# The order of the first weight slabs and of the norm rows in the DMA queue of a decoder step

## The edit

The order of loads in SyncE's stream changes. Slabs 2 and 3, whose places are memory of the sampled row's attention, are issued once the sampled row is summed (`s_sum`) and four small stores out of that memory have ended. Only then comes the wait for the last attention head (`a_pv`), and behind it slabs 0 and 1. The residual rows `xo` and the norm's rows `lnp` are issued once TensorE has made the first own scores (`sc_ps`, step 9), ahead of slab 4, and no longer after the recurrence's output is ready (`y_ready`). `lnp` is placed directly behind `xo`, so that both lie over `kx` and `vx`.

```diff
     r2c = ExitStack()
     xo = sb(r2c, "xo", [NR, D])
+    lnp = sb(r2c, "lnp", [NR, 2, D])
     z = sb(r2c, "z", [NC, D])
     x1 = sb(r2c, "x1", [NC, D])
-    lnp = sb(r2c, "lnp", [NR, 2, D])
...
         sp.wait_ge(sdec_y, 1)
         sp.dma_start(a["swkv_out"], swk[:, :, :]).then_inc(att_left, 16)
-        sp.wait_ge(a_pv, H)
         sp.wait_ge(s_sum, 1)
         sp.wait_ge(att_left, 64)
...
-        for l in range(RAW + 1):
+        for l in (2, RAW):
             slab(l)
-
-        sp.wait_ge(xt_ready, 2 * STEPS)
-        slab(RAW + 1)
-
-        sp.wait_ge(state_ready, NB)
-        sp.wait_ge(y_ready, 1)
+        sp.wait_ge(a_pv, H)
+        for l in (0, 1):
+            slab(l)
+
+        sp.wait_ge(sc_ps, 1)
         sp.dma_start(xo[:, :], a["xo"]).then_inc(xo_landed, 16)
         for k, n in enumerate(("ln1_g", "ln1_b")):
             sp.dma_start(lnp[:, k, :], a[n].broadcast_to([NR, D])).then_inc(ln1_landed, 16)
+
+        sp.wait_ge(xt_ready, 2 * STEPS)
+        slab(RAW + 1)
+
+        sp.wait_ge(state_ready, NB)
+        sp.wait_ge(y_ready, 1)
         sp.dma_start(cstate[:, :, :], a["cstate"]).then_inc(xo_landed, 16)
```

More of the change, by code:

```diff
@@ L671, in slab @@
             sp.dma_start(slab_raw(l)[:, 0:n], a["late"][l, :, 0:n]).then_inc(slab_landed[(l - 1) % RING if l else RING], 16)
-        for l in range(RAW + 1):
+        for l in (2, RAW):
             slab(l)
+        sp.wait_ge(a_pv, H)
+        for l in (0, 1):
+            slab(l)
+        sp.wait_ge(sc_ps, 1)
+        sp.dma_start(xo[:, :], a["xo"]).then_inc(xo_landed, 16)
+        for k, n in enumerate(("ln1_g", "ln1_b")):
+            sp.dma_start(lnp[:, k, :], a[n].broadcast_to([NR, D])).then_inc(ln1_landed, 16)
         sp.wait_ge(xt_ready, 2 * STEPS)
@@ L680, in _ @@
         sp.wait_ge(y_ready, 1)
-        sp.dma_start(xo[:, :], a["xo"]).then_inc(xo_landed, 16)
-        for k, n in enumerate(("ln1_g", "ln1_b")):
-            sp.dma_start(lnp[:, k, :], a[n].broadcast_to([NR, D])).then_inc(ln1_landed, 16)
         sp.dma_start(cstate[:, :, :], a["cstate"]).then_inc(xo_landed, 16)
```

## The program it belongs to

```python
def decoder_layer(x, ..., w_out, ln1_g, ln1_b, w_ffn_in, conv_w, conv_b, w_ffn_out, ln2_g, ln2_b):
    h, k_new, v_new, wkv_T = token_mixer(x, ..., w_out)       # concat(attention, recurrence) @ w_out
    x1 = layer_norm(ALPHA * x + h, ln1_g, ln1_b)
    f, conv_T = conv_ffn(x1, conv_prev, w_ffn_in, conv_w, conv_b, w_ffn_out)
    y = layer_norm(ALPHA * x1 + f, ln2_g, ln2_b)
    return y, k_new, v_new, x[:, -1, :], wkv_T, conv_T

def conv_ffn(x, conv_prev, w_ffn_in, conv_w, conv_b, w_ffn_out):
    hu = x @ w_ffn_in                                         # 1024 -> 2 * 2816
    gate_pre, up = hu[..., :D_FF], hu[..., D_FF:]
    ...
    h = jax.nn.silu(c) * up                                   # c: causal convolution of gate_pre
    return h @ w_ffn_out, ext[:, -(CONV_W - 1):]
```

## The kernel as it stood

| what | value |
|---|---|
| time, median of three runs (lowest to highest) | 399.68 us (399.06 to 401.61) |
| the profiled execution's own time | 399.06 us |
| its span, slowest core (core 6) | 397.2 us (the others 393.5 to 396.6) |
| PE busy | 375.7 us (95%) |
| DVE busy | 281.4 us (71%) |
| ACT busy | 196.4 us (50%) |
| DMA, mean over the span | 156 GB/s |
| chain that ended last, by engine | PE 74%, DVE 10%, ACT 7%, DMA 6%, issue 2% |

### One profiled run, no edit

The page is one execution under the profiler, slowest core; times in us unless marked ns, Lnnn a source line. Parts: engine busy times, 40 slices in busy tenths (PEclk is TensorE's granted clock), DMA queues, the critical chain, the costliest instruction groups (busy, mean ns, idle before and its releaser), DMA issues.

```text
span 396.6 us, 9124 instructions; the slowest of 8 cores (393.5 to 397.2 us)
## 1 busy us (share of the span) xinstructions
PE 375.7 (95%) x3906; PEld 294.5 (74%) x3906; DVE 281.4 (71%) x480; ACT 196.4 (50%) x261; POOL 19.7 (5%) x23
## 2 busy tenths in 40 slices
PE   7899999999999998899999999899999999999992
PEld 2799999999999987587698879797545555556550
DVE  1676963798976263487565575777889989989934
ACT  3576555456345245424434321467457667577701
POOL 0000000000000214010000000000100000000400
PEclk9999999999999999999999999999999999999997
DMA  7863332353120051010000004999959999999400
GB/s 195 271 245 131 106 136 87 113 200 120 53 90 19 28 152 29 17 30 18 15 16 2 2 17 157 324 326 301 280 219 257 363 355 334 345 334 348 172 0 27
DMA packets 11140, 61.80 MB, mean 156 GB/s; under 512 B 2774, under 2 KB 3186, under 8 KB 8156
## 3 DMA queue, kind: packets, MB, share of 16 engines
q1 hardware_dynamic: 11100, 61.23, 46.6%
HBM read 60.37 MB, written 0.85 MB: 154 GB/s over the span
## 4 chain that ended last, share of the span: by engine, by line
PE 74%; DVE 10%; ACT 7%; DMA 6%; issue 2%; SPq 0%; ACTq 0%; DVEq 0%
PE banks L1703 70%; DMA raw<-in_late 3%; DMA x_raw<-in_x 3%; DVE slab_lows L1157 2%; ACT s_hi L1071 2%; PE banks L1955 1%; DVE last_low L1157 1%; DVE late_low L1157 1%; ACT xx L991 1%; PE banks L2025 1%; PE banks L1916 1%; ACT hu L1088 1%; DVE conv L1160 1%; DVE jtmp L1595 0%; DVE sscore L1354 0%
## 5 line engine op out<-in xcount | busy, mean ns | idle before, releaser
L1703 PE MATMUL banks<-x_hi,w_hi 128*128 128x258 f32 x272 | 76.6, 289 | 2.3 <-ACT x_hi L844 2.3
L1703 PE MATMUL banks<-x_lo,w_hi 128*128 128x258 f32 x272 | 76.6, 284 | 1.1 <-DVE x_lo L1157 1.1
L1703 PE MATMUL banks<-x_hi,w_lo 128*128 128x258 f32 x272 | 76.6, 284 | 0.0
L1703 PEld LDWEIGHTS banks<-x_hi,w_hi 128*128 128x128 f32 x272 | 50.6, 189 | 5.0 <-issue 3.4
L1703 PEld LDWEIGHTS banks<-x_lo,w_hi 128*128 128x128 f32 x272 | 51.4, 189 | 1.6 <-issue 0.7
L1703 PEld LDWEIGHTS banks<-x_hi,w_lo 128*128 128x128 f32 x272 | 51.3, 189 | 0.0
L1157 DVE TENSOR_TENSOR slab_lows<-raw,s_hi 128x3072 fp32r<-128x3072 f32 (+1 forms) x11 | 41.1, 3744 | 2.7 <-ACT s_hi L1071 2.7
L753 ACT ACTIVATE w_hi<-w_raw 128x1024 fp32r<-128x1024 f32 x17 | 18.0, 1061 | 35.0 <-DMA w_raw<-in_w 34.9
L1071 ACT ACTIVATE s_hi<-raw 128x3072 fp32r<-128x3072 f32 (+1 forms) x11 | 33.8, 3082 | 2.7 <-DMA raw<-in_late 2.5
L1703 PE MATMUL banks<-s_hi,x_hi 128*67 128x512 f32 x66 | 28.8, 449 | 0.0
L1157 DVE TENSOR_TENSOR w_lo<-w_raw,w_hi 128x1024 fp32r<-128x1024 f32 x17 | 20.7, 1225 | 10.9 <-ACT w_hi L753 10.5
(11 more groups left out here) (356 smaller groups left out, 792.3 us busy)
## 6 DMA issues: line engine op xcount, KB each, us to landing
raw<-in_late SPq DMA_DIRECT2D x11, 2048.0 KB, 13.7
w_raw<-in_w SPq DMA_DIRECT2D x17, 512.0 KB, 3.9
raw_late<-in_late SPq DMA_DIRECT2D x3, 2048.0 KB, 13.4
raw_last<-in_late SPq DMA_DIRECT2D x3, 2048.0 KB, 12.7
own_raw<-in_w_qr SPq DMA_DIRECT2D x3, 1024.0 KB, 6.1
x_raw<-in_x SPq DMA_DIRECT2D x4, 516.0 KB, 10.2
first_float<-in_late SPq DMA_DIRECT2D x1, 2048.0 KB, 10.4
abias<-in_abias SPq DMA_DIRECT2D x8, 132.0 KB
```

Of the source, the lines that this page charges most:

```text
L1703: return pe.matmul(out, l, r, start=start, stop=stop)
```

## A guess before measuring

The prediction took TensorE to set the end where the loads move. Its only gain was -0.5 us of idle time, with nothing from earlier slabs or rows, giving 399.2 us, range 397.2 to 401.4 us.

## Measured

New time over old: 1.0108, so slower.

The change made the kernel slower: a median of 405.12 us over 12 runs against 400.95 us of the kernel before over 12 runs beside them, a ratio of 1.0108 with a 95% interval of 1.0080 to 1.0137. On a second chip the same kernel gave 1.0085 (1.0046 to 1.0123). Some executions of every kernel are a few per cent longer, with a lower granted TensorE clock on one or more cores, and the ratios leave them out. The profiled execution of after took 405.06 us; its slowest core is again core 6, with a span of 402.9 us against 397.2 us.

The account below looks back on a forecast made before the run.

Parts of the forecast that it names:

- the 2.43 us of idle time between 248 and 259 us: In the recurrence: TensorE idle 2.43 us under a full DMA share, taken as instructions arriving late behind slab traffic.
- -0.5 us in sum: Between 248 and 259 us: traffic spread from 232 us moves part of the idle time forward and removes part, -0.5 us.
- The strongest way to a slower end: Recurrence: slab 0 lands after 252.64 us, exceeding 1.75 us slack; near 257 us gives about 402 us; over 1% slower: 0.06.
- Slabs 2, 3 and 4 are not waited for where the chain passes: FFN from 303 us: TensorE busy 43.00 of 43 us, no slab waited for, so earlier slabs shorten nothing.
- The rows gained nothing by leaving early: Residual and norm rows, issued at 275.12 us before the change, were not waited for; moving them gains nothing directly.

## Review

### Why the prediction was wrong

**The main cause.** TensorE ran out of instructions. It gets them through the DMA in blocks of 256 (30 packets of 16 KB in the profile), and slab packets that fill the DMA delay them. The change put 4 MB into the DMA some 10 us earlier, over dense code of the recurrence. The packet of the block needed in step 9 moved 0.25 us after TensorE had begun the block ahead of it in the kernel before, and 3.84 us in the changed one; each of the 30 stops in the two traces ends 0.6 to 1.6 us after such a packet has ended. In steps 8 and 9 no core had stopped before; after, five of eight do. In step 10 the mean stop grew from 0.47 to 2.17 us. Over steps 8 to 11 the stops grew from 1.06 to 3.53 us in the mean of the cores, and the stretch that holds these steps from 33.70 to 37.87 us. With slabs 2 and 3 early alone it was 37.15 us, with the rows early alone 34.87 us, with a quarter of the two slabs early 34.76 us, and 36 more products ahead of the same code moved the stops of steps 8, 10 and 11 by exactly 36 products.

**The step that failed.** The forecast was 399.2 us; the changed kernel took 405.12 us, beside 400.95 us for the kernel before. The prediction took the 2.43 us of idle time between 248 and 259 us for instructions arriving late behind slab traffic, and that was right: on core 6 nearly all of it is two such stops, of 1.24 and 1.17 us. Then it said that with the same bytes spread from 232 us on, part of it moves forward and part goes, -0.5 us in sum. That term has the wrong sign: +2.5 us of stops in the mean, and some 1.7 us more of slower products behind them. The bytes are the same, but not the code beneath them. Before, slabs 1 to 3 went in large part beside steps 10 and 11 and the sparser products behind them (on core 6 a block lasts 11.3 us there, and 5.8 us from step 8 to step 9). After, the DMA is full from 234 us (share 1.06 from 234 to 236 us), and the blocks needed in steps 8 and 9 come late too: +0.8 us of stops. The larger part, +1.7 us, is in step 10, which had slab traffic before as well: its packet moved 2.99 us after TensorE had begun the block ahead, and now 4.76 us. That it waits longer because more slabs are under way by then is my reading; no run took that apart. What I should have counted is block ends under a full DMA, not bytes.

**What the sum left out.** A stop costs more than its own length. On core 6 the eight `s,wt` products took 1.95 us behind a stop of 1.62 us, and 1.16 us before; over both long stops such excesses add up to 3.1 us ((1.95 - 1.16) + (1.14 - 0.68) + (1.38 - 1.09) behind the first, (1.77 - 1.11) + (2.96 - 2.08) behind the second). The granted clock was 0.57 from 241 to 245 us and 1.00 all through this stretch before. The Trainium skill has two levels for it, 1.2 and 2.4 GHz, set by how busy TensorE has been ("TensorE: Matmul & The Clock Gate", "Part 1: The HAM clock gate"); the trace agrees: with the rows alone early, sixteen equal products (`nu_later,xf`) took 3.52 us at a granted clock of 0.50 and 1.90 us once it was back at 1.00. In the mean, 4.17 us of longer stretch less 2.47 us of longer stops leaves 1.7 us, which I put down to the clock. The granted clock fits: in this stretch six of the eight cores ran for a while at 0.50, 3.8 us in the mean of all eight, and none did before; at half speed that costs 1.9 us at most (an estimate). No run took the clock apart from the stops.

**The strongest way to a slower end** was named wrongly: slab 0, behind slabs 2 and 3, would land so late as to hold ScalarE up. It did land later on core 6, near 255 us, as it was issued only at 244.38 us (the working had it end near 250), but ScalarE waited 2.72 us for it (3.19 before) and then 3.98 us for TensorE, so nothing hung on it. The forecast of about 402 us for that case has no run behind it.

**What held.** Slabs 2, 3 and 4 are not waited for where the chain passes, and loading them early gains nothing: the FFN's TensorE stays busy throughout (39.00 of 39 us), and from slab 4's issue to the end the mean was 133.8 us before and 134.0 us after. The rows gained nothing by leaving early. But "gains nothing" was taken for "costs nothing".

**What stays open.** The two parts alone give 1.0063 and 1.0047, together 1.0108; with these intervals I can't say more than that both cost time. The time at which a block is asked for is not in the trace; that it waits in the DMA is read from its packet, which moves some 4 us later under slabs, and from the stops, which end behind the packets. Nor did I find an order that is faster than the kernel before: with slabs 1 to 3 held back, the recurrence was the quickest (33.35 us), but VectorE then waited up to 5.4 us for the residual rows and the convolution's state, and the whole took 1.0063 of the kernel before.

### What to carry to other kernels

An early prefetch is not free just because no one waits for its data: in a fully unrolled kernel the instructions come through the same DMA, and a dense stretch of small matmuls (here 128 products, most of 64 columns, and their weight loads in 5 to 7 us) uses a block up faster than the next one came through a full DMA. Look for stops of a few tenths of a us to nearly 4 us that the profile puts down to "issue", inside a group of equal instructions and a fixed number of instructions apart; put bulk loads beside long, few instructions instead, as in this kernel's FFN, where TensorE was busy for 39.00 of 39 us with 167 products under a full DMA. Then look at the granted clock behind each stop, since the clock can cost several times the stop (here, once, 6.3 us behind 1.45 us).

### What the runs showed of the hardware that was not expected

- Under a full DMA (share 1.00, about 340 GB/s) TensorE stopped at block ends for up to 3.73 us. In steps 8 and 9 the kernel before shows no such stop on any core; the packets of the blocks that begin there moved before slab 0 was issued, and the one of step 9 moved 0.25 us, in the mean, after TensorE had begun the block ahead (3.84 us under slabs).
- A stop ends with the packet: over the eight profiles all 124 stops of 0.2 us or more end 0.6 to 1.7 us, 1.4 us in the mean, after an instruction packet has ended.
- Some stops bring the clock down and others don't, and how long it stays down varies much: 3 to 4 us behind the stop of 1.62 us in step 8 of the changed kernel, and some 14 us behind a stop of 1.45 us in step 11 with the rows alone early, with TensorE busy 6.00 of 6 us throughout. The stop of 1.24 us in step 10 of the kernel before left the granted clock at 1.00.
- One slab of 2 MB by itself is enough: with slab 0 alone in flight when the packet waited, four of eight cores stopped for about 1 to 1.5 us in step 10.
